# A first expert stage whose gate columns are copied by ScalarE, with tap copies earlier in the group and more table buffers

## What was changed

Three things are changed. The gate column of a step (128x1, PSUM to SBUF) is copied by ScalarE right after its slot copy, and no more by VectorE ahead of the hidden values; this holds for both expert layers. The copy of a group's taps by VectorE moves from the head of the step after its multiplication to the same step, behind the copy of the turned hidden values, and TensorE waits for it before it writes to that bank again. FT has four buffers instead of two, and ET has two again from group 9 on: these three new buffers are slices of `side.ring`, which holds slices of another weight during the first steps, so their first use waits until `part_used` says that those are used up. The buffers of the FT inputs stay two.

```diff
-                self.FT = [at(512 + 1024 * i, 1024) for i in range(2)]
+                self.FT = [at(512 + 1024 * i, 1024) for i in range(2)] + [slices[:, 1 + i, :] for i in range(2)]
-                self.ET = [spare[:, 0:1024], spare[:, 1024:2048]]
+                self.ET, self.late_odd = [spare[:, 0:1024], spare[:, 1024:2048]], slices[:, 0, :]
...
     def traffic(self, act, i):
                     if m + 2 < NAT:
                         self.load_f(act, m + 2)
-                    act.dma_start(f_d[:, m, :], self.FT[m % 2]).then_inc(self.f_stored[m % 2], 16)
+                    act.dma_start(f_d[:, m, :], self.FT[m % 4]).then_inc(self.f_stored[m % 4], 16)
...
     def away(self, act, i, n):
-                et = self.ET[a % 2 if a < self.PAIRED else 0]
+                et = self.late_odd if a % 2 and a >= self.PAIRED else self.ET[a % 2]
                 if n == 0:
-                    before = a - 2 if a < self.PAIRED else a - 1
-                    wait(act, self.e_stored[before % 2], 16 * (before // 2 + 1))
+                    wait(act, self.e_stored[a % 2], 16 * (a // 2))
+                    if a == self.PAIRED:
+                        act.wait_ge(part_used, SIDE * (W_SIDE + N_SIDE))
...
-            def head(self, dve, i):
-                m = self.pair(i - 2)
-                if m is not None:
-                    self.taps_out(dve, m)
...
     def from_state(self, dve, f):
-                out = self.FT[m % 2][:, 512 * h:512 * h + 512]
+                out = self.FT[m % 4][:, 512 * h:512 * h + 512]
...
                     if m == 0:
+                        dve.wait_ge(part_used, SIDE * (W_SIDE + N_SIDE))
                     dve.wait_ge(self.f_in[m % 2], 64 * same)
-                    wait(dve, self.f_stored[m % 2], 16 * (m // 2))
-                    wait(dve, self.k_mm, m - 1)
+                    wait(dve, self.f_stored[m % 4], 16 * (m // 4))
+                    wait(dve, self.k_mm, m - 3)
...
     scalar engine, each step
                                 copy(ST[i % 2][:, :], PS[:, 3, 0:256]).then_inc(s["slotsT"], 1)
+                                copy(gc[:, i % 2:i % 2 + 1], PS[:, 3, 256:257]).then_inc(s["gate_column"], 1)
...
     vector engine, each step
-                                dve.wait_ge(s["slotsT"], i + 1)
-                                if s5:
-                                    s5.head(dve, i)
-                                dve.tensor_copy(gc[:, i % 2:i % 2 + 1], PS[:, 3, 256:257]).then_inc(s["gate_column"], 1)
...
                                 dve.tensor_copy(hT[:, :], PS[:, 3, 256:384]).then_inc(s["hidT"], 1)
+                                if s5 and s5.pair(i - 1) is not None:
+                                    s5.taps_out(dve, s5.pair(i - 1))
...
     tensor engine, each step
+                                if s5 and s5.pair(i - 2) is not None:
+                                    pe.wait_ge(s5.k_out, s5.pair(i - 2) + 2)
...
                                     s5.turn(pe, i, 2)
+                                    if s5.pair(i - 1) is not None:
+                                        pe.wait_ge(s5.k_out, s5.pair(i - 1) + 2)
                                     s5.turn(pe, i, 3)
```

More of the change, by code:

```diff
@@ L1446, in build, with __init__ @@
             PAIRED = FIRST_F - 2
-            def __init__(self, scope, spare, route):
+            def __init__(self, scope, spare, route, slices):
                 mem = G[:, :, :, :].rearrange("p a r d -> p (a r d)")
@@ L1461, in __init__ @@
                 self.e_stored = pair("e_stored")
-                self.f_in, self.f_built, self.f_stored = pair("f_inputs"), sem("s5_f_built"), pair("f_stored")
-                self.e0_step, self.k_mm, self.k_out = sem("s5_e0_step"), sem("s5_taps_multiplied"), sem("s5_taps_out")
+                self.f_in, self.f_built = pair("f_inputs"), sem("s5_f_built")
+                self.f_stored = [sem(f"s5_f_stored{i}") for i in range(len(self.FT))]
+                self.k_mm, self.k_out = sem("s5_taps_multiplied"), sem("s5_taps_out")
             def pair(self, i):
@@ L1534, in finish @@
                 for x in self.f_stored:
-                    sp.wait_ge(x, 16 * 8)
+                    sp.wait_ge(x, 16 * 4)
             def ready(self, dve):
@@ L1617, in tensor @@
                         mm = pe.matmul(PS[32 * q:32 * q + 32, 3, 3 * P:4 * P], self.E0[:, 128 * x + 32 * q:128 * x + 32 * q + 32],
-                                       self.FT[m % 2][:, (2 * q + x) * P:(2 * q + x + 1) * P], start=(x == 0), stop=(x == 1), skip_group_check=True)
+                                       self.FT[m % 4][:, (2 * q + x) * P:(2 * q + x + 1) * P], start=(x == 0), stop=(x == 1), skip_group_check=True)
                 mm.then_inc(self.k_mm, 1)
@@ L1788, in run @@
                         route = sb(n + "route", [P, R_W], F32, scope)
-                        s5 = S5Build(scope, spare[:, :], route)
+                        s5 = S5Build(scope, spare[:, :], route, side.ring)
                         HT = columns(spare[:, :])
@@ L2059, in _ @@
                             if side:
-                                s5.head(dve, steps)
                                 side.vector(dve, steps)
```

## The computation

```python
def moe(h, router_w, router_bias, w_gate, w_up, w_down, s_gate, s_up, s_down):
    scores = jax.nn.sigmoid((t @ router_w).astype(jnp.float32))
    _, idx = lax.top_k(scores + router_bias[None, :], TOP_K)            # 6 of 64
    w_sel = jnp.take_along_axis(scores, idx, axis=-1)
    w_sel = w_sel / jnp.sum(w_sel, axis=-1, keepdims=True) * ROUTED_SCALE
    gates = jnp.zeros((n_rows, N_EXPERTS), jnp.float32).at[jnp.arange(n_rows)[:, None], idx].set(w_sel)
    hidden = jax.nn.silu(jnp.einsum("td,edf->tef", t, w_gate)) * jnp.einsum("td,edf->tef", t, w_up)
    routed = jnp.einsum("tef,efd->td", hidden * gates[..., None], w_down)
    shared = (jax.nn.silu(t @ s_gate) * (t @ s_up)) @ s_down
    return routed + shared

def s5_scan(u_g, h0, lam_re, lam_im, log_dt, b_re, b_im, c_re, c_im, reverse):
    lam_bar = jnp.exp(lam * dt)
    b_bar = ((lam_bar - 1.0) / lam)[..., None] * b
    bu = jnp.einsum("blgc,gpc->blgp", u_g, b_bar)
    bu = bu.at[:, first].add(lam_bar[None] * h0)
    _, states = lax.associative_scan(ssm_combine, (a, bu), axis=1, reverse=reverse)
    y = jnp.real(jnp.einsum("gcp,blgp->blgc", c, states))
```

## The kernel as it stood

| what | before |
|---|---|
| median of three runs | 1215.12 us |
| the profiled execution, its time | 1209.49 us |
| its span in the profile | 1207.7 us |
| granted TensorE clock, mean | 0.913 |
| PE busy | 969.6 us (80%) |
| DVE busy | 554.9 us (46%) |
| ACT busy | 325.3 us (27%) |
| bytes moved by DMA | 400.58 MB, mean 332 GB/s |
| gate copy, each (56 in the kernel, 28 in layer 0) | 0.15 us |
| tap copy, each (16) | 0.28 us |

### Profiler output for the unedited kernel

How to read it: one execution, slowest core, us unless ns; L and a number is a source line. 1 busy time by engine, 2 the same in 40 slices (tenths; PEclk the granted TensorE clock), 3 DMA queues, 4 the chain that set the end, 5 groups by cost and what they waited for, 6 DMA issues and landing times. The chain is left out here.

```text
span 1207.7 us, 24425 instructions
## 1 busy us (share of the span) xinstructions
PE 969.6 (80%) x10328; PEld 675.1 (56%) x10328; DVE 554.9 (46%) x1164; ACT 325.3 (27%) x665; POOL 228.0 (19%) x240
## 2 busy tenths in 40 slices
PE   5789897979888738977955784598799999998994
PEld 1676687645545425545633673397655565565652
DVE  7753446435444637537636618335622222222224
ACT  1453423223222112111112416433311222221222
POOL 3000001022222202232410300000113233243310
PEclk9899898989898969898988777799789999999998
DMA  9968498899977976698899869994798999989994
GB/s 362 339 230 288 178 411 330 342 408 355 402 299 257 401 298 218 248 405 339 325 415 374 271 192 374 383 333 185 311 415 338 384 405 358 407 350 409 353 416 162
DMA packets 134556, 400.58 MB, mean 332 GB/s; under 512 B 32416, under 2 KB 70152, under 8 KB 110768
## 3 DMA queue, kind: packets, MB, share of 16 engines
q1 hardware_dynamic: 87504, 312.39, 67.0%
q0 software_dynamic: 28208, 61.02, 13.2%
q10 hardware_dynamic: 18736, 25.61, 5.9%
HBM read 467.66 MB, written 21.36 MB: 405 GB/s over the span
## 5 line engine op out<-in xcount | busy, mean ns | idle before, releaser
L2052 DVE TENSOR_TENSOR moe_y_low<-PS,moe_y_high 128x512 fp32r<-128x512 f32 x112 | 76.3, 690 | 141.7 <-ACT moe_y_high L1914 129.1
L2101 PE MATMUL PS<-moe_slots,moe_x_high 128*128 128x256 f32 x448 | 126.1, 312 | 16.7 <-DVE moe_slots L1996 6.9
L1914 ACT ACTIVATE moe_y_high<-PS 128x512 fp32r<-128x512 f32 x112 | 66.6, 597 | 211.7 <-PE PS L2216 211.2
L2101 PE MATMUL PS<-moe_slots,moe_x_low 128*128 128x256 f32 x448 | 120.9, 301 | 1.6 <-issue 1.4
L1900 POOL DMA_INDIRECT raw<-in_exp_gate_up,moe_extra_rows x64 | 66.5, 1039 | 277.7 <-PE PS L2166 222.2
L2101 PEld LDWEIGHTS PS<-moe_slots,moe_x_high 128*128 128x128 f32 x448 | 92.8, 207 | 31.6 <-issue 22.9
L2135 PE MATMUL PS<-moe_y_high,moe_slotsT 128*128 128x512 f32 x224 | 95.4, 426 | 2.9 <-DVE moe_y_low L2052 2.9
L2101 PEld LDWEIGHTS PS<-moe_slots,moe_x_low 128*128 128x128 f32 x448 | 93.1, 208 | 4.1 <-issue 3.9
L2135 PE MATMUL PS<-moe_y_low,moe_slotsT 128*128 128x512 f32 x224 | 90.1, 402 | 0.0
L2039 DVE SCALAR_TENSOR_TENSOR moe_hid<-moe_silu,moe_gate_columns,PS 128x128 f32<-128x128 f32 x56 | 19.5, 348 | 142.6 <-ACT moe_silu L1943 142.1
L1900 POOL DMA_INDIRECT raw<-in_exp_w_down,moe_extra_rows x64 | 67.4, 1053 | 81.0 <-PE PS L2216 66.4
(11 more groups left out here) (499 smaller groups left out, 1943.2 us busy)
## 6 DMA issues: line engine op xcount, KB each, us to landing
moe_tile<-in_exp_gate_up SPq DMA_DIRECT2D x96, 1024.0 KB
moe_tile<-in_exp_w_down SPq DMA_DIRECT2D x96, 512.0 KB
raw<-in_exp_gate_up SPq DMA_DIRECT2D x32, 1024.0 KB
raw<-in_exp_w_down SPq DMA_DIRECT2D x32, 512.0 KB
part_slices<-in_ada_w SPq DMA_DIRECT2D x30, 512.0 KB
G<-in_ada_w SPq DMA_DIRECT2D x22, 512.0 KB, 9.8
raw<-in_ada_w SPq DMA_DIRECT2D x8, 1024.0 KB, 10.8
s_into_state<-moe_columns ACTq DMA_DIRECT2D x16, 512.0 KB
```

Of the source, the lines that this page charges most:

```text
L1914: copy = lambda o, i: act.activation(o, i, ACT.Copy)
L2052: tt(Yl[:, at], PS[:, h, :], Yh[:, at].bitcast(F32), ALU.subtract).then_inc(s["y_low"], 1)
L2101: mm = pe.matmul(out, x[:, r, 2 * c + j, :], S[p % 2][:, r, :], start=(r == 0 and h == 0), stop=(r == 1 and h == 1), skip_group_check=True)
```

## Timing with the edit

The edit saved 2.5% of the run time.

The changed kernel takes 1181.6 us (median of ten runs, 1178.01 to 1185.69); the kernel before, run again beside it, takes 1212.55 us (ten runs, 1207.1 to 1217.5). The ratio is 0.9746, with a 95% interval of 0.9723 to 0.9769: 31 us less.

The account below looks back on a forecast made before the run. Transfers, with gaps from waits, were taken to pace layer 0's expert steps of 410 to 670 us: 224 us of DMA work at share 0.92 takes 243 instead of 260 us, a 17 us gain, giving 1198 us, range 1186 to 1212.

Parts of the forecast that it names:

- the waits for stores were the cause: Layer 0's expert steps, 410 to 670 us: gaps in transfers come from store waits, ScalarE 20.5 us (ET), VectorE 47.0 us (FT).
- the moved copies only take table products out from behind a blocked VectorE: Gate copy (0.15 us) and tap copy (0.28 us) shift little work, only freeing TensorE's table products from a blocked VectorE; no gain given.
- the single ET was a stall of about 20 us: In 410 to 670 us ScalarE waited 20.5 us for a store from the single late ET buffer, TensorE 18.7 us behind it.
- waits for inputs would take the place of the FT waits: VectorE's FT work: inputs stay in two buffers, loaded late, so a good part of the 47.0 us FT wait becomes input waits.
- these waits would hold the stage below the pace of the transfers: 410 to 670 us: remaining input waits keep the DMA share at 0.92, 243 us, gain 17 us; 0.95 would give at most 25.
- nothing outside of 410 to 670 us would change: Gain was counted only in layer 0's expert steps of 410 to 670 us; layer 1 keeps its time, earlier steps got no term.
- the small inputs' queue might be the limit: Strongest way to be no faster: that queue carries both builders' traffic, 20 us return as input waits, about 1214 us; no separate chance.

## Afterwards

### Why the prediction was too small

The kernel became 31 us faster (1212.55 to 1181.6 us, ratio 0.9746); 1198 us had been forecast from a time before of 1215.12 us, a gain of 17 us, and 1186 us as the lower end.

**The main cause** of the 31 us is the second ET buffer from group 9 on. With it alone taken back, the changed kernel took 1204.88 us, 0.9939 of the time before: 23 of the 31 us are lost. The other way round, ET's buffer added to a kernel that had only the new order of the copies brought the ratio from 0.9959 to 0.9774, 22 us.

**That the waits for stores were the cause: right for ET, not shown for FT.** All buffers together, without the new order, gave a ratio of 0.9771. What the four FT buffers add is small and not clear of the noise: with two of them again the ratio was 0.9774 (0.9735 to 0.9813), a median 6 us higher. Its trace shows where they may help: beside two ET buffers, VectorE waited 16.4 us for an FT store up to the start of step 14, and that step took 18.4 us against 13.6 us.

**That the moved copies only take table products out from behind a blocked VectorE: right in cause, but no price was put on it.** The new order alone gave 0.9959, 5 us. The traces put it down to the gate copy: with the gate copy alone back on VectorE, steps 12 to 17 took 99.6 us against 92.4 us in the changed kernel, the same as with both copies in their old places (99.5 us). The time of the whole kernel does not settle it by itself (ratio 0.9801, 0.9764 to 0.9837, against 0.9723 to 0.9769).

**That the single ET was a stall of about 20 us: right in cause, but it was weighed only by what it left of the DMA share.** It cost in three steps. With ET alone taken back, step 13 took 37.7 us against 25.9 us in the changed kernel; step 16 had another store wait of 10.06 us and took 21.7 us against 13.0 us; and step 10, the first with the single buffer, took 19.0 us against 14.9 us. These make 24.6 us; the steps 14 and 15 between them were as short as in the changed kernel (12.9 and 13.6 us against 13.6 and 13.7 us), so their slowness in the kernel before (16.4 and 15.9 us) was not ET's. While TensorE stood, the loads under way were finished and no new ones started (SyncE issued weights at 416.79 us and next at 445.00 us): the transfers' share was 1.02 up to 430 us, then 0.49 between 440 and 470 us, which is 15 us of idle DMA engines out of 30. In the changed kernel the same stretch has 0.84.

**That waits for inputs would take the place of the FT waits: right.** VectorE stood 48.5 us ahead of FT work where it had stood 53.1 us, and with a third set of input buffers none of it was left.

**That these waits would hold the stage below the pace of the transfers: wrong, and this is the step that failed.** The sum took the DMA work of the stage, 224 us from 410 to 670 us, and divided it by a share of 0.92, below layer 1's 0.95, for the waits for inputs that would be left; 0.95 was given as the most that could come back, 25 us. The stage reached that bound: 212 us of DMA work took 246.4 us before (0.86) and 222.8 us after (0.95), 23.6 us less. The mean of 0.86 hid where the gaps were. In the kernel before, steps 13 to 17 ran at 0.71 (98.4 us), and steps 18 to 27, which held all of VectorE's waits for FT stores, at 0.96 already (148.0 us). Nearly all of the stage's gain, 19.7 us, came from the first part, by ET and the gate copy; the second part stayed at 0.96 and took 144.1 us. So the waits of VectorE in the second part, for stores before and for inputs after, left the share where it was, and there was no reason to lower it for them. Taking the 48.5 us of them away did not shorten the stage either: with the third set of input buffers it took 225.1 us at a share of 0.95, and the kernel 0.9767 of the time before (0.9722 to 0.9813), against 0.9746 without it. VectorE then waited elsewhere, 59.8 us for the high parts of the result behind the down products, where it had waited 11.3 us. That these products waited for weights is argued from the full DMA engines, since the profile names no releaser.

**That nothing outside of 410 to 670 us would change: wrong for the steps before it.** They took 4.7 us less, which is a third of what the forecast missed, and the term stood at nothing. The single ET begins to wait in step 10, ahead of the stretch that was looked at: 4.85 us in the trace before, and the step took 18.7 us before and 14.9 us after. Step 12, where the gate copy stood behind table work, went from 16.7 to 13.6 us; step 0 took 2.7 us more, without a cause that a run shows. Layer 1 did keep its time as far as the runs can tell: from the end of layer 0's steps to the end of the kernel took 551.5 us before and 547.6 us after, and 548.4 to 554.3 us in the four kernels that had one or both sets of buffers or the order of the copies taken back, shortest in the one with the old order, so the 3.9 us are within the spread of single executions.

**That the small inputs' queue might be the limit: it had a share in step 13, but not in the time.** With the stall gone, TensorE still stood 10.7 us in that step, while ScalarE sat in its own DMA issues. The transfers ran at 409 GB/s and a share of 1.02 in those 30 us, so nothing was lost to the DMA engines by it.

### What to carry to other kernels

The same single buffer cost little or much by what else was moving. In the kernel before, a 512 KB store held its buffer 10.6 us in step 10 and 12.7 us in step 16, where one of the two weight queues moved nearly no bytes, and 28.9 us in step 13, where both did; the share of the DMA engines was 0.96 to 1.02 in all three. This is read from one trace and not tested. The stall of step 13 then let the transfers run dry, so its cost is to be read over the steps that follow as well.

To forecast such a change, first take the share of the DMA engines step by step and not over the whole stage: only a stretch below the share that a like stage reaches has time to give back. A stretch at that share has little, whatever waits stand in it; idle time of an engine whose work is not what frees the next loads is slack there. Then look for the same wait ahead of the steps with the largest stall too. Where several buffers are added at once, the short one in the steps below full share is the first to look at.

### What the runs showed of the hardware

A DMA issue on ScalarE is not always cheap. It took 0.33 to 0.60 us as a rule, but 5.00, 3.47, 4.02 and 2.58 us for four issues between 414 and 432 us of the changed kernel, while both builders' inputs and stores went through its queue and both weight queues were busy; the engine's next operation waited 15.1 us. What holds such an issue no run isolates. The same pattern stands in every run with two ET buffers (longest issue 4.00 to 5.80 us), and between 395 and 470 us in none with the single ET, where ScalarE stood for the store instead.

In stretches where all three queues had work they got equally many packets through, not equally many bytes. The DMA view of the changed kernel from 404 to 420 us (queue, packets, MB, share of the 16 engines):

```profile
q0 software_dynamic: 555, 3.76, 57.0%
q1 hardware_dynamic: 558, 2.57, 39.4%
q10 hardware_dynamic: 556, 0.25, 5.5%
```

From 420 to 430 us they had 325, 329 and 325 packets, from 588 to 600 us 369, 373 and 370. ScalarE's queue (q10) moved a tenth of the bytes of SyncE's queue (q1) in as many packets: its packets are small. This fits the slow inputs: those issued from 574.31 us on, four of 64 to 70 KB, let VectorE go on at 599.47 us, 25 us later, while the weights streamed. The Trainium skill says so of the engines (page "DMA: Bandwidth & Descriptors", section "Queues, rings and completion order"): each DMA engine goes round the queues that have work for it, a packet at a time. The trace agrees, with 555, 558 and 556 packets; that the profile counts the page's packets is taken as given and not shown.
